# Second gate and up pair of the feed-forward stages undivided, row-quarter sums on VectorE

### Which function is being tuned?

```python
def rmsnorm(x, g):
    xf = x.astype(jnp.float32)
    y = xf * lax.rsqrt(jnp.mean(xf * xf, axis=-1, keepdims=True) + EPS)
    return (y * g.astype(jnp.float32)).astype(x.dtype)

def swiglu(x, w_in, w_out):
    gate, up = jnp.split(x @ w_in, 2, axis=-1)
    return (jax.nn.silu(gate) * up) @ w_out

def ffn_sublayer(x, pre_g, post_g, w_in, w_out):
    return x + 0.5 * rmsnorm(swiglu(rmsnorm(x, pre_g), w_in, w_out), post_g)
```

### Which lines change?

Pair 1 of both stages becomes undivided like pair 0, with buffers of its own; pairs 2 to 21 stay divided. The sums of row quarters move from GpSimd to VectorE, in the time of pair 1; the last of them is made in place. ScalarE rounds the weights of pair 1 behind the fourth and seventh scaled row block. Counts of semaphores are shifted accordingly (`nth`, `done`).

```diff
-                self.w0 = [Split(f"{tag}_w0g", first_at, KD, P), Split(f"{tag}_w0u", A_EV, KD, P)]
+                self.whole = [[Split(f"{tag}_w0g", first_at, KD, P), Split(f"{tag}_w0u", A_EV, KD, P)],
+                              [Split(f"{tag}_w1g", A_H + 2 * T, KD, P), Split(f"{tag}_w1u", A_H + 2 * T + 2048, KD, P)]]
...
+            WHOLE = 2
+
             def done(c, n=P3):
-                return 2 + 7 * (c - 1) + n if c else 2
+                return 2 * WHOLE + 7 * (c - WHOLE) + n if c >= WHOLE else 2 * c + 2
+
+            def nth(c):
+                return c - WHOLE + 1
...
                 def _(pool):
...
-                    pool.wait_ge(s_xg, 4)
-                    pool.tensor_tensor(x.sums[x.T1], x.quarter(0, 0), x.quarter(0, 1), ALU.subtract).then_inc(s_sum, 1)
-                    first_sums(1)
-                    pool.wait_ge(s_xg, KD)
-                    pool.tensor_tensor(x.sums[x.T3], x.quarter(0, 1), x.quarter(1, 1), ALU.subtract).then_inc(s_sum, 1)
-                    pool.wait_ge(s_sum, 2)
-                    if tail is None:
-                        pool.wait_ge(s_mm, 1)
-                    pool.tensor_tensor(x.sums[x.T2], x.sums[x.T3], x.quarter(0, 0), ALU.subtract).then_inc(s_sum, 1)
-                    second_sums(1)
-                    pool.wait_ge(s_sum, 3)
-                    pool.wait_ge(s_mm, done(0))
-                    pool.tensor_tensor(x.sums[x.T4], x.sums[x.T2], x.quarter(1, 0), ALU.add).then_inc(s_sum, 1)
-                    for c in range(2, KF):
+                    for c in range(WHOLE, KF):
                         first_sums(c)
                         second_sums(c)
...
                 def _(pe):
...
-                    for c in range(1, KF):
+                    for side in range(2):
+                        pe.wait_ge(s_w0l[side], 2)
+                        if side == 1:
+                            pe.wait_ge(nrm.root, 1)
+                            if pages is not None:
+                                pe.wait_ge(pages.s_vc, 1)
+                        for k in range(KD):
+                            m = both_sides(1, k, side)
+                        m.then_inc(s_mm, 1)
+                    for c in range(WHOLE, KF):
                         pair(c)
...
                 def _(act):
...
                         scaled(k)
+                        if k in (3, 6):
+                            ex.round_whole(act, 1, k // 6)
                     if tail is not None:
                         nrm.prime(act, 2)
-                    round_A(1)
-                    round_R(1)
-                    if tail is not None:
                         nrm.take_root(act, 6, KD)
-                    round_x(2, x.T3)
+                    round_A(WHOLE)
+                    round_x(1, x.T3)
                     round_x(2, x.T1)
-                    round_B(1)
+                    round_R(WHOLE)
+                    silu(0)
                     round_x(3, x.T2)
-                    round_S(1)
-                    for c in range(1, KF):
-                        if c > 1:
+                    round_B(WHOLE)
+                    round_S(WHOLE)
+                    silu(1)
+                    for c in range(WHOLE, KF):
+                        if c > WHOLE:
                             round_S(c)
-                        silu(c - 1)
+                            silu(c - 1)
+                        else:
+                            round_x(4, x.T4)
                         keep_first(c)
...
                 def _(dve):
...
                             if k:
                                 rest_of_rows(k)
+                            if k == 4:
+                                ex.rest_of_whole(dve, 1, 0)
                     if pages is not None:
                         pages.add(dve)
-                    rest_of_A(1)
-                    rest_of_R(1)
-                    rest_of_x(1, x.T3)
+                        ex.rest_of_whole(dve, 1, 0)
+                    ex.rest_of_whole(dve, 1, 1)
...
+                    first_x_sums()
                     if pages is not None:
                         pages.keep_values(dve, 7)
+                    third_x_sum()
+                    rest_of_x(1, x.T3)
+                    gate_whole(0)
+                    last_x_sum()
+                    rest_of_A(WHOLE)
                     rest_of_x(2, x.T1)
...
+                    rest_of_R(WHOLE)
+                    hidden_whole(0)
                     rest_of_x(3, x.T2)
...
+                    gate_whole(1)
+                    rest_of_B(WHOLE)
+                    rest_of_S(WHOLE)
+                    hidden_whole(1)
                     rest_of_x(4, x.T4)
-                    rest_of_A(2)
-                    difference(1)
-                    up_second_half(1)
-                    rest_of_R(2)
-                    for c in range(2, KF):
+                    gate_first_half(WHOLE)
+                    rest_of_A(WHOLE + 1)
+                    difference(WHOLE)
+                    up_second_half(WHOLE)
+                    rest_of_R(WHOLE + 1)
+                    for c in range(WHOLE + 1, KF):
```

More of the change, by code:

```diff
@@ L371, in _ @@
                         act.activation(x.rows_h(k), cut(xT[:, k, :]), ACT.Copy, scale=gain(k)).then_inc(s_xh, 1)
-                    ex.round_first(act, 0)
+                    ex.round_whole(act, 0, 0)
                 @block.gpsimd
@@ L501, in _ @@
                         dve.scalar_tensor_tensor(x.rows_l(k), cut(xT[:, k, :]), gain(k), x.rows_h_f32(k), ALU.mult, ALU.subtract).then_inc(s_xl, 1)
-                    ex.rest_of_first(dve, 0)
+                    ex.rest_of_whole(dve, 0, 0)
                     pages.cross(dve, 0, LOTS)
@@ L644, in __init__ @@
                 self.sums = [part(f"{tag}_xs{j}", 2304 * j + 1152, KD // 2, HALF) for j in range(7)]
-                self.xg = at(A_XG, KD, T)
+                self.xg = part(f"{tag}_xg", A_XG, KD, T)
             def block(self, j):
@@ L683, in load_first, with round_whole, rest_of_whole @@
                 self.load(sp, 0)
[L685 to L691, removed]
+            def round_whole(self, act, c, side):
+                self.landed(act, c, side)
+                act.copy(self.whole[c][side].h, self.raw[c][side]).then_inc(self.s_w0h[side], 1)
+            def rest_of_whole(self, dve, c, side):
+                dve.wait_ge(self.s_w0h[side], c + 1)
+                dve.tensor_tensor(self.whole[c][side].l, self.raw[c][side], self.whole[c][side].h_f32, ALU.subtract).then_inc(self.s_w0l[side], 1)
         def ffn(tag, ex, w_out, pre, post, nrm, x, tail=None, pages=None, beside=None, ahead=None, early=None):
-            raw, w0, s_w0l = ex.raw, ex.w0, ex.s_w0l
+            raw, whole, s_w0l = ex.raw, ex.whole, ex.s_w0l
             wA = Split(f"{tag}_wa", A_W, KD, P)
@@ L746, in _ @@
                     for c in range(2, KF):
-                        if c == 2:
+                        if c < 2 + WHOLE:
                             for side in range(2):
-                                sp.wait_ge(s_w0l[side], 1)
+                                sp.wait_ge(s_w0l[side], c - 1)
                         else:
-                            sp.wait_ge(s_lA, c - 2)
-                            sp.wait_ge(s_lB, c - 2)
-                            sp.wait_ge(s_r, 4 * (c - 2))
+                            sp.wait_ge(s_lA, nth(c - 2))
+                            sp.wait_ge(s_lB, nth(c - 2))
+                            sp.wait_ge(s_r, 4 * nth(c - 2))
                         ex.load(sp, c)
@@ L759, in _ @@
                     for s in range(2):
-                        sp.wait_ge(s_lA, LAST - 1 + s)
-                        sp.wait_ge(s_lB, LAST - 1 + s)
-                        sp.wait_ge(s_r, 4 * (LAST - 1 + s))
+                        sp.wait_ge(s_lA, nth(LAST - 1 + s))
+                        sp.wait_ge(s_lB, nth(LAST - 1 + s))
+                        sp.wait_ge(s_r, 4 * nth(LAST - 1 + s))
                         load_out(sp, s, 0)
@@ L786, in _ @@
                 def _(pool):
-                    def sum_of(j, out_, a, b, op):
-                        pool.tensor_tensor(out_, a, b, op).then_inc(s_sum, 1)
                     def first_sums(c):
@@ L827, in _, with both_sides @@
                 def _(pe):
-                    def both_sides(k, side):
-                        w = w0[side]
+                    def both_sides(c, k, side):
+                        w = whole[c][side]
                         for n, (a, e) in enumerate([(w.h, 0), (w.h, 1), (w.l, 0)]):
                             for half in range(2):
-                                m = pe.matmul(PS[:, 2 * side + half, 0:HALF], a[:, k, :], x.of(k, half)[e],
+                                m = pe.matmul(PS[:, 4 * c + 2 * side + half, 0:HALF], a[:, k, :], x.of(k, half)[e],
                                               start=(k == 0 and n == 0), stop=(k == KD - 1 and n == 2))
@@ L845, in pair @@
                     def pair(c):
```

(136 more changed lines are left out.)

15 lines of the change are left out of this document (7 added, 8 removed).

### What did one profiled run look like?

One profiled execution on the slowest core, in us unless ns is written; L12 is line 12 of the kernel. 1 busy time (PEld: TensorE's weight loads), 2 busy tenths in 40 slices (PEclk: granted clock), 3 DMA queues, 4 the chain that ended last, 5 costly groups with the idle time before them and its releaser, 6 DMA issues. The chain is left out here.

```text
span 1799.4 us, 38570 instructions
## 1 busy us (share of the span) xinstructions
PE 1618.6 (90%) x15875; PEld 1504.3 (84%) x15875; DVE 1001.1 (56%) x1714; ACT 735.5 (41%) x1175; POOL 386.0 (21%) x308
## 2 busy tenths in 40 slices
PE   4579999999979999989869998787996999999996
PEld 3579999999968999987747676557995899999996
DVE  5577777762252136735556675545327877778223
ACT  0454444531153222324347665345317444445112
POOL 0245555400000000001200001441003455550000
PEclk8889999999989999989879999899998999999998
DMA  9734555242113432321261002684211333332221
GB/s 289 237 112 140 173 170 158 80 121 81 48 53 106 129 83 82 83 63 48 83 153 50 26 2 86 226 260 118 83 48 48 91 95 96 95 87 81 81 80 52
DMA packets 260014, 188.75 MB, mean 105 GB/s; under 512 B 29908, under 2 KB 229072, under 8 KB 259699
## 3 DMA queue, kind: packets, MB, share of 16 engines
q1 hardware_dynamic: 250264, 172.38, 32.8%
q10 hardware_dynamic: 9596, 14.18, 2.5%
HBM read 175.09 MB, written 24.81 MB: 111 GB/s over the span
## 5 line engine op out<-in xcount | busy, mean ns | idle before, releaser
L841 PE MATMUL PS<-f_x,f_wr_h 128*128 128x288 f32 x672 | 140.2, 303 | 13.5 <-DVE f_x L1070 13.5
L916 PE MATMUL PS<-f_h_h,f_out_w_h 128*128 128x288 f32 x704 | 151.2, 296 | 1.0 <-DVE f_h_l L1132 1.0
L916 PE MATMUL PS<-f_h_h,f_out_w_l 128*128 128x288 f32 x704 | 150.7, 296 | 0.0
L916 PE MATMUL PS<-f_h_l,f_out_w_h 128*128 128x288 f32 x704 | 150.6, 295 | 0.0
L1127 DVE TENSOR_TENSOR f_out_w_l<-f_out_raw,f_out_w_h 128x1408 fp32r<-128x1408 f32 x32 | 52.0, 1624 | 155.8 <-ACT f_out_w_h L984 155.8
L841 PE MATMUL PS<-f_x,f_ws_h 128*128 128x288 f32 x672 | 137.1, 296 | 1.6 <-DVE f_e L1097 1.4
L841 PE MATMUL PS<-f_x,f_wa_h 128*128 128x288 f32 x672 | 135.8, 296 | 0.9 <-DVE f_wa_l L1074 0.9
L841 PEld LDWEIGHTS PS<-f_x,f_wr_h 128*128 128x128 f32 x672 | 111.4, 194 | 13.9 <-issue 13.9
L795 POOL TENSOR_TENSOR f_sr<-f_raw,f_raw 128x512 f32<-128x512 f32 x42 | 87.1, 2075 | 144.7 <-PE PS L841 143.8
L916 PEld LDWEIGHTS PS<-f_h_h,f_out_w_h 128*128 128x128 f32 x704 | 113.3, 189 | 1.6 <-DVE f_h_l L1132 1.6
L916 PEld LDWEIGHTS PS<-f_h_l,f_out_w_h 128*128 128x128 f32 x704 | 113.2, 188 | 0.0
(11 more groups left out here) (462 smaller groups left out, 4251.7 us busy)
## 6 DMA issues: line engine op xcount, KB each, us to landing
f_raw<-in_ffn_w_in SPq DMA_DIRECT2D x88, 512.0 KB, 5.2
f_out_raw<-in_ffn_w_out SPq DMA_DIRECT2D x32, 704.0 KB, 4.7
arena<-in_cache_slc_kv SPq DMA_DIRECT2D x60, 256.0 KB, 3.9
mq_raw<-in_w_in SPq DMA_DIRECT2D x20, 512.0 KB, 3.6
arena<-in_cache_cmp_kv SPq DMA_DIRECT2D x32, 256.0 KB, 10.8
arena<-in_cache_cmp_kv ACTq DMA_DIRECT2D x32, 256.0 KB, 8.4
arena<-in_cache_win_kv SPq DMA_DIRECT2D x8, 1024.0 KB, 8.2
mo_raw<-in_w_out SPq DMA_DIRECT2D x16, 512.0 KB, 3.9
```

The source lines that it names most:

```text
L841: m = pe.matmul(PS[:, bank, 0:HALF], a[:, k, :], b[:, k, :], start=(start and k == 0 and n == 0), stop=(k == KD // 2 - 1 and n == 2), skip ...
L916: end = pe.matmul(PS[:, 2 * c + half, 0:HALF], a[:, k, :], b[:, q, half * HALF:(half + 1) * HALF], start=(q == 0 and n == 0), stop=(q == K ...
```

### How fast was the old version?

| what | value |
|---|---|
| median of three runs | 1806.3 us |
| the profiled execution: its time, its span | 1801.22 us, 1799.4 us |
| mean granted TensorE clock | 0.955 |
| TensorE busy with matmuls | 1618.6 us, 90% |
| VectorE busy | 1001.1 us, 56% |
| ScalarE busy | 735.5 us, 41% |
| GpSimd busy | 386.0 us, 21% |

### Did it help?

Faster: a run takes 1.3% less time than it did.

The changed kernel takes 1785.01 us (median of four runs, 1777.93 to 1786.19) against 1806.36 us before (also the median of four): ratio 0.987, 95% interval 0.9845 to 0.9894. The profiled execution spans 1783.0 us (before 1799.4), at a mean granted clock of 0.958 (before 0.955). VectorE is busy for 992.1 us (before 1001.1) although it has taken over eight sums, and GpSimd for 352.1 us (before 386.0).

What follows compares the result with a forecast made beforehand. TensorE was taken to bound both feed-forward stages. Removing 21.7 us, less 1.5 us of waits per stage and about 1.2 us in stage two, left about 17 us: 1789 us, likely between 1781 and 1800.

Steps and rivals of the forecast that it cites:

- the cause and the place: First divided pair of both stages: TensorE waits there for sums' rests; an undivided pair needing no sums removes that.
- the sums came late because GpSimd made them: First divided pair: one sum takes 3.59 us on GpSimd, and the rest on VectorE 1.34 us when alone.
- The removed term: First divided pair: 12.7 us replace 23.2 and 23.9 us, removing 10.5 and 11.2 us, 21.7 us together.
- the allowance of 1.5 us of waits per stage: Given back at the new first divided pair, as VectorE's queue may not be done in time: 1.5 us per stage.
- the comparison of VectorE's whole queue: About 15 operations, near 20 us, set against some 13 us from the undivided pair's start until all sums are needed.
- The 1.2 us for the rows of stage two: Given back in stage two: added rounding on ScalarE and its rest on VectorE among the rows feeding TensorE, about 1.2 us.
- The way to the other side: First divided pair waits as before behind VectorE's longer queue; 1.6 us more per stage, about 1810 us; no separate chance.

### Why was the prediction right?

**The main cause.** The change is faster because TensorE now has 12.8 us of work that needs no sums at the very place where it used to wait. Before, the first divided pair took 23.2 us in one stage and 23.9 us in the other for 11.1 us of matmuls: some 8.6 and 9.0 us without a matmul, nearly all of it waits for VectorE, and a granted clock of 0.78 and 0.79 over the two stretches. Now the undivided pair takes 12.8 us at full clock and the divided pair behind it finds every operand ready at least 2.7 us early, with no wait in either stage. The stages are 9.2 and 10.6 us shorter in the traces, and the time fell from 1806.4 to 1785.0 us, a ratio of 0.987 (0.9845 to 0.9894). The prediction, 1789 us with a range from 1781 to 1800, had the cause and the place right.

**Neither half of the change does it alone.** With the undivided pair and the sums left on GpSimd the kernel took 1794.5 us (ratio 0.9931, 0.9908 to 0.9954); with the sums moved to VectorE and the second pair still divided, 1801.5 us (0.9981, 0.9958 to 1.0003). By themselves they give 0.7% and 0.2%, the latter not clear of zero, and 1.3% together. The undivided pair supplies the cover; the sums on VectorE keep its queue free of waits for GpSimd and of most operations that stretch beside GpSimd's. The prediction said that the sums came late because GpSimd made them, at 3.59 us for one. That is half of it: when VectorE made them, in 1.3 to 2.5 us each, without the cover, TensorE still waited 6.3 us in stage one, because VectorE then had 20 us of work without a break. Some 6 us of these were operations lengthened beside GpSimd's weight sums, an estimate from the same operations' times alone.

**The removed term was right.** 10.5 and 11.2 us per stage were to be removed by putting 12.7 us where 23.2 and 23.9 us stood. The trace has 12.8 us in both stages. Stage one shows 9.2 us and not 10.4 us because pair 0 ahead of it ran at a granted clock of 0.89 in the profiled execution and took 1.2 us longer. With only VectorE's later queue lengthened, and the same program up to there, that clock was 1.00, so this is no fixed cost of the change. But both kernels with the undivided pair and the sums on GpSimd showed the lower clock too (0.89 and 0.88), so it may be a frequent one.

**The term that was mis-sized** is the allowance of 1.5 us of waits per stage at the first divided pair; none were there. The step that failed is the comparison of VectorE's whole queue, some 20 us, with the 13 us until that pair starts. The queue was sized well: in stage one it ran from 111.4 to 132.9 us, 21.5 us. But it begins 3.6 us ahead of the undivided pair, and TensorE doesn't need its end when the divided pair starts: the first weight's rest is needed 13 us after the undivided pair began, the last sum's rest 8 us later, and the queue runs ahead of both. Without that allowance the same sum gives 21.7 - 1.2 = 20.5 us; the medians differ by 21.4 us.

**The 1.2 us for the rows of stage two came out in number, but the cause given for it is not shown.** The prediction put it down to the second pair's rounding on ScalarE and its rest on VectorE, which now stand among the rows. From its first matmul to the end of pair 0 that stretch grew from 24.6 to 25.7 us. But in both kernels that have the same rounding and rest there and leave the sums on GpSimd it took 23.9 us, less than before, so the two do not cost 1.2 us by themselves. The changed kernel differs from these two there in that GpSimd, free of the sums, makes its four weight sums among the rows, and four VectorE operations beside them take 1.82 to 1.84 us instead of some 0.8 us; the first line below is one of these operations alone:

```profile
1359.68 0.81 DVE L607 SCALAR_TENSOR_TENSOR arena<-arena,gT,norm_rows 128x576 f32<-128x576 f32 x1
...
1363.10 1.84 DVE L607 SCALAR_TENSOR_TENSOR arena<-arena,gT,norm_rows 128x576 f32<-128x576 f32 x1
...
1362.53 1.80 POOL L801 TENSOR_TENSOR f_sr<-f_raw 128x512 f32<-128x512 f32 x1
```

With VectorE's later queue lengthened, the same four are long and the stretch is 25.7 us again. That the weight sums lengthen it is therefore likely, but no run moved them alone. That this term fits is luck as far as its stated cause goes.

**The way to the other side was real, and some 3 us of lead away.** The prediction named VectorE's longer queue as what could bring the waits back, for about 1810 us. With six more operations in VectorE's queue per stage (11.3 us in stage one and 9.2 us in stage two, as the trace shows them) the kernel took 1804.4 us, 19 us more than without them: waits of 5.9 and 5.4 us came back, and matmuls at the lower clock behind them cost some 4.3 us more in each stage. So VectorE is the next limit of this place.

**What GpSimd costs VectorE.** With the sums on GpSimd, but the third made early enough that VectorE need not wait for it in stage one, the kernel took 1790.6 us. Stage one was then as short as in the changed kernel (252.0 against 251.9 us, each from one execution). Stage two kept 2.9 us of waits, although VectorE began its rests as early as in the changed kernel, because five of them took 6.2 us more beside GpSimd's sums of rows and of weights, where the changed kernel's GpSimd is idle. The longest, a rest of 1.22 us, took 3.70 us: it finished 1.1 us after GpSimd's sum of 3.79 us, which had begun before it. The Trainium skill, in "SBUF — State Buffer", section "SBUF: two separate sides", calls the port pair that the two engines share "an exclusive lock, not a bandwidth split", held for a whole operation by whichever starts first, where VectorE's has two inputs in SBUF and GpSimd's reads SBUF. Both are so here, and this trace agrees for that pair of operations, within the roughness of GpSimd's spans.

**What stays open.** The part between the two feed-forward stages is the same program in all the kernels and took between 999.9 and 1005.6 us; no run says why. The profile of one execution is therefore not good to better than some 6 us here, and stage lengths were compared instead. Whether the clock of 0.89 at pair 0 is in the timed runs too can't be seen, and what sets it is open: the same wait of 2.79 us stood ahead of pair 0 where the clock was 0.88 or 0.89 and where it was 1.00.

### What carries over to other kernels?

When an engine waits for operands that others must derive, work that needs none of them can be worth more than cheaper arithmetic: 12 more matmuls per stage (1.6 us), together with the sums moved to VectorE, took away 12 us of waiting and slow matmuls; without the move the time gained was half. To judge whether such a filler suffices, set each operand's time of readiness against the time of its own first use, not the whole queue against the first use. And count a sum on GpSimd at what it does to VectorE beside it, not as free: one of 3.8 us cost a VectorE operation 2.5 us.

### What did the runs show of the hardware?

A wait of TensorE can cost some 1.7 times its length. Behind waits of 2.44 and 3.45 us the granted clock was 0.66 and 0.52 over the next 24 and 25 matmuls, mostly the lower of its two levels (1.2 instead of 2.4 GHz), which cost 1.7 and 2.6 us more. Behind waits of up to 1.3 us in the kernel with the sums on GpSimd the clock stayed at 1.00. With the sums on VectorE and the second pair divided it was 1.00 behind a wait of 1.64 us in stage one, and 0.64 over the next 4.7 us behind one of 1.79 us in stage two. And the same wait of 2.79 us ahead of pair 0 was followed by 1.00 in two executions and by 0.88 to 0.89 in three, so the length of the wait alone does not settle it. The Trainium skill, in "GPSIMD Engine Reference", section "Engine selection", has GpSimd about twice as slow as VectorE for elementwise work on two inputs; here the sums of 1152 elements in each partition took 2.7 to 3.8 us on GpSimd and 1.35 us on VectorE when alone, which agrees, and the slower ones on GpSimd ran beside VectorE's work.
